# Pooling sums by one scan, gate banks emptied at once, GpSimd out of the last two LayerNorms, statistics matmuls placed later

### What is the reference?

```python
h = x @ w_in                       # (B, T, 4608)
...
y_a = a_bg * causal_depthwise_conv(a_cg * a_v, conv_a_w, conv_a_b) * silu(a_z)
...
u_b = causal_depthwise_conv(b_v * sigmoid(b_g), conv_b_w, conv_b_b)   # width 31
y_b = silu(layer_norm(u_b, ln_b_g, ln_b_b)) * silu(b_z)
...
# group g of 4: trailing mean over POOL_WINDOWS[g] = (2, 4, 8, 16) positions, minus the token
mean = (cs_g - cs_shift) / count
p = (mean - uf[..., sl]) @ pool_w[g] + pool_b[g]
y_c = p * pool_scale * silu(c_z)
...
out = concatenate([y_a, y_b, y_c], axis=-1) @ w_out
return layer_norm(ALPHA * x + out, ln_g, ln_b)
```

### What does the change do?

The 1 to 4 adds of a pooling chain become one running scan, s[t] = s[t-1] + u[t] - u[t-w], started from a small reduction over the 16 positions before the tile; the window of 2 becomes one subtraction of a halved input. Two chains may run at once. The silu gate of mixer C leaves its bank in a generator of its own, started when its matmuls end; the scratch buffers that C shares with A are taken when A is done. The wait before the two pairs of squared-statistics matmuls grows by 1.5 us on the modelled clock. At the end, the last chunk but one has both affine steps on VectorE, full width, and the six chunks before it have both on GpSimd.

```diff
...
         def new_cu():
-            return take((Z_UB, Z_CU, Z_CU + 2112)[rot("cu", 3)], F32, 528, 2)
+            i = rot("cu", 3)
+            if i == 2:
+                yield lambda: a_left[0] == 0
+            return (yield from take((Z_CU, Z_CU + 2112, Z_UB)[i], F32, 528, 2))
+
+        a_left = [0]
...
             f = yield from square(1)
-            yield f
+            yield f + 1.5
             yield lambda: spare(2)
...
             f = yield from square(3)
-            yield f
+            yield f + 1.5
             sqmm(2)
             f = sqmm(3)
             lnb_busy[0] = False
...
                 S["sA"] = yield from take((Z_SA, Z_SA + 2048, Z_SG + 2048)[ia], F32, N)
+                a_left[0] -= 1
                 f = act(cA.ap, ua.ap[:, d:d + N], AF.Identity, ua.res + [R_par[li]], cA.res, scale=pcol(li, g, 0), bias=pcol(li, g, 3))
...
+            a_left[0] += 1
             S["v"] = group(u, 12 + 4 * g, i0, M, last)
             spawn(S["v"][1], path())
...
                 Pu, _ = S["u"]
-                f = act(cu.ap[:, 16:16 + M], Pu.ap[:, 0:M], AF.Copy, Pu.res, cu.res[1:], psum=True)
+                w = POOL_W[g]
+                sc = 0.5 if w == 2 else None
+                ic = rot("c", 2)
+                first = blk == 0 and t == 0
+                if w > 2 and not first:
+                    P.add("dve", lambda e: e.tensor_reduce(out=ini_t[:, ic, 0:1], in_=cu.ap[:, 16 - w:16], axis=AX.X, op=ALU.add),
+                          reads=cu.res[:1], writes=[R_ini[ic]], cost=0.2)
+                f = act(cu.ap[:, 16:16 + M], Pu.ap[:, 0:M], AF.Copy, Pu.res, cu.res[1:], scale=sc, psum=True)
                 if not last:
                     nu = yield from new_cu()
-                    act(nu.ap[:, 0:16], Pu.ap[:, M - 16:M], AF.Copy, Pu.res, nu.res[:1], psum=True)
+                    act(nu.ap[:, 0:16], Pu.ap[:, M - 16:M], AF.Copy, Pu.res, nu.res[:1], scale=sc, psum=True)
                     bufs[("cu", u, i, t + 1)] = nu
                 elif blk == 0:
-                    act(tC_t[:, g, :], Pu.ap[:, M - 16:M], AF.Copy, Pu.res, [R_tC[g]], psum=True)
+                    act(tC_t[:, g, :], Pu.ap[:, M - 16:M], AF.Copy, Pu.res, [R_tC[g]], scale=sc, psum=True)
                 Pu.free()
                 yield f
-                yield lambda: not chain_busy[0]
-                chain_busy[0] = True
-                ic = rot("c", 2)
-                lv = []
-                for k in range(2):
-                    lv.append((yield from take(Z_LV + 2112 * k, F32, 528)))
-                src, sh, lo = cu, 1, 1
-                for lev in range(g + 1):
-                    dst = lv[lev % 2]
-                    a = 16 + d if lev == g else lo
-                    f = tt("dve", dst.ap[:, a:16 + M], src.ap[:, a:16 + M], src.ap[:, a - sh:16 + M - sh], ALU.add, src.res, dst.res)
-                    src = dst
-                    sh *= 2
-                    lo += sh
-                    if lev < g:
-                        yield f
-                if blk == 0 and t == 0:
-                    c0 = 16 + HALO - i0
-                    tt("dve", src.ap[:, c0:c0 + 16], src.ap[:, c0:c0 + 16], corr_t[:, g, :], ALU.mult, src.res + [R_corr], src.res)
-                dpl = yield from take(Z_DPL + 1024 * ic, BF16, N)
-                f = stt(dpl.ap, src.ap[:, 16 + d:16 + M], 1.0 / POOL_W[g], cu.ap[:, 16 + d:16 + M], ALU.mult, ALU.subtract,
-                        src.res + cu.res, dpl.res)
-                for b in lv:
-                    b.free()
+                body = slice(16 + d, 16 + M)
+                if w == 2 and not first:
+                    yield lambda: a_left[0] == 0
+                    dpl = yield from take(Z_DPL + 1024 * ic, BF16, N)
+                    f = tt("dve", dpl.ap, cu.ap[:, 15 + d:15 + M], cu.ap[:, body], ALU.subtract, cu.res, dpl.res)
+                else:
+                    sm = yield from take(Z_LV + 2112 * ic, F32, 528)
+                    if w == 2:
+                        f = tt("dve", sm.ap[:, body], cu.ap[:, body], cu.ap[:, 15 + d:15 + M], ALU.add, cu.res, sm.res)
+                    else:
+                        ini = 0.0 if first else ini_t[:, ic, 0:1]
+                        f = P.add("dve", lambda e: e.tensor_tensor_scan(
+                            out=sm.ap[:, 16:16 + M], data0=cu.ap[:, 16:16 + M], data1=cu.ap[:, 16 - w:16 + M - w], initial=ini,
+                            op0=ALU.add, op1=ALU.subtract), reads=cu.res + [R_ini[ic]], writes=sm.res,
+                            cost=0.15 + M * 0.0021, port=True).fin
+                    yield f
+                    if first:
+                        c0 = 16 + HALO - i0
+                        tt("dve", sm.ap[:, c0:c0 + 16], sm.ap[:, c0:c0 + 16], corr_t[:, g, :], ALU.mult, sm.res + [R_corr], sm.res)
+                    yield lambda: a_left[0] == 0
+                    dpl = yield from take(Z_DPL + 1024 * ic, BF16, N)
+                    if w == 2:
+                        f = stt(dpl.ap, cu.ap[:, body], -2.0, sm.ap[:, body], ALU.mult, ALU.add, sm.res + cu.res, dpl.res)
+                    else:
+                        f = stt(dpl.ap, sm.ap[:, body], 1.0 / w, cu.ap[:, body], ALU.mult, ALU.subtract, sm.res + cu.res, dpl.res)
+                    sm.free()
                 cu.free()
-                chain_busy[0] = False
-                sC = yield from take(Z_SC + 1024 * ic, BF16, N)
-                yield lambda: "z" in S
-                Pz, fz = S["z"]
-                yield fz
-                act(sC.ap, Pz.ap[:, 0:N], AF.Silu, Pz.res, sC.res, psum=True)
-                Pz.free()
+                yield lambda: "sC" in S
+                sC = S["sC"]
                 yield f + 2.0
                 Pp = yield from new_bank()
                 o = P.add("pe", lambda e: e.matmul(Pp.ap[:, 0:N], lhsT=pw_t[:, li, g, :], rhs=dpl.ap, start=True, stop=True),
@@ -921,11 +936,18 @@
                 sC.free()
                 y_done(u, 8 + g, t)
 
+            def gz():
+                yield lambda: a_left[0] == 0
+                sC = yield from take(Z_SC + 1024 * rot("sC", 3), BF16, N)
+                act(sC.ap, Pz.ap[:, 0:N], AF.Silu, Pz.res, sC.res, psum=True)
+                Pz.free()
+                S["sC"] = sC
+
             S["u"] = group(u, 28 + 2 * i, i0, M, last)
             spawn(S["u"][1], path())
-            S["z"] = group(u, 28 + 2 * i + 1, tok0, N, last)
-
-        chain_busy = [False]
...
                 elif lastc:
                     f = max(f, scale(slice(0, 512)))
+                elif nextlast:
+                    f = max(f, scale(full))
...
                     store("sp", b)
                     return
+                elif nextlast:
+                    f = shift(full)
                 else:
                     P.add("dve", lambda e: e.tensor_scalar(out=mv_t[0:n, pp, 3:4], in0=mv_t[0:n, pp, 0:1],
                                                            scalar1=mv_t[0:n, pp, 2:3], scalar2=-1.0, op0=ALU.mult, op1=ALU.mult),
                           reads=[R_mv[pp]], writes=[R_mv[pp]], cost=0.2)
                     f = act(Rt, Rt, AF.Identity, Rr + [R_mv[pp]], Rr, scale=mv_t[0:n, pp, 2:3], bias=mv_t[0:n, pp, 3:4])
                     yield f
-                    if s == len(chunks) - 2:
-                        a, b = slice(0, 512), slice(512, 1024)
-                        f = tt("dve", Rt[:, b], Rt[:, b], lnbc_t[0:n, 0, b], ALU.mult, [Rr[1], R_lnbc], [Rr[1]])
-                        f = max(f, tt("pool", Rt[:, a], Rt[:, a], lnbc_t[0:n, 0, a], ALU.mult, [Rr[0], R_lnbc], [Rr[0]]))
-                        yield f
-                        tt("pool", Rt[:, b], Rt[:, b], lnbc_t[0:n, 1, b], ALU.add, [Rr[1], R_lnbc], [Rr[1]])
-                        f = tt("pool", Rt[:, a], Rt[:, a], lnbc_t[0:n, 1, a], ALU.add, [Rr[0], R_lnbc], [Rr[0]])
-                        yield f
-                        store("sp", full)
-                        return
                     f = tt("pool", Rt, Rt, lnbc_t[0:n, 0, :], ALU.mult, Rr + [R_lnbc], Rr)
                     yield f
-                    f = tt("dve", Rt, Rt, lnbc_t[0:n, 1, :], ALU.add, Rr + [R_lnbc], Rr)
+                    f = tt("pool", Rt, Rt, lnbc_t[0:n, 1, :], ALU.add, Rr + [R_lnbc], Rr)
...
```

More of the change, by code:

```diff
@@ L10 @@
 ALU = mybir.AluOpType
+AX = mybir.AxisListType
 D_MODEL = 1024
@@ L338, in build_nc @@
     Z_SC = Z_SG + 2048
+    assert Z_SC + 3 * 1024 <= Z_UA + 2 * 2056
     assert Z_Q + 2 * 2048 <= Z_UB
@@ L365, in build_nc @@
         tC_t = sb("tailC", [128, 4, 16], F32)
+        ini_t = sb("ini", [128, 2, 1], F32)
         st_t = sb("stt", [128, 2, 2, 6], F32)
@@ L388, in build_nc @@
         R_ps = mk("ps", 7)
+        R_ini = mk("ini", 2)
         R_x1 = mk("x1_", NBLK * 8)
@@ L588, in build_nc @@
         bufs = {}
-        ctr = {"ua0": 0, "a0": 0, "sg": 0, "ub": 0, "U": 0, "a": 0, "ua": 0, "cu": 0, "c": 0, "X": 0, "sq": 0}
+        ctr = {"sC": 0, "ua0": 0, "a0": 0, "sg": 0, "ub": 0, "U": 0, "a": 0, "ua": 0, "cu": 0, "c": 0, "X": 0, "sq": 0}
```

(7 more changed lines are left out.)

### What did one profiled run look like?

The page is one execution under the profiler, slowest core; times in us unless marked ns, Lnnn a source line. Parts: engine busy times, 40 slices in busy tenths (PEclk is TensorE's granted clock), DMA queues, the critical chain, the costliest instruction groups (busy, mean ns, idle before and its releaser), DMA issues.

```text
span 824.7 us, 16248 instructions; the slowest of 8 cores (820.3 to 824.7 us)
## 1 busy us (share of the span) xinstructions
PE 778.2 (94%) x5208; PEld 405.8 (49%) x5208; DVE 527.3 (64%) x816; ACT 397.9 (48%) x648; POOL 299.6 (36%) x377
## 2 busy tenths in 40 slices
PE   3899999879999999999999989999999999999992
PEld 1566666544444444445555556766444444444440
DVE  1221369886655678487655647968756647888685
ACT  0222475345555695244555568535534448544421
POOL 3120168455101135437111026734610114772443
PEclk9999999999999999999999999999999999999997
DMA  8988879976666665554765679894457676440022
GB/s 120 159 149 157 190 102 165 142 103 123 174 171 143 164 147 64 80 77 66 170 158 122 166 136 190 127 135 63 76 159 182 149 188 179 65 74 3 1 103 102
DMA packets 59314, 104.01 MB, mean 126 GB/s; under 512 B 7232, under 2 KB 28224, under 8 KB 58720
## 3 DMA queue, kind: packets, MB, share of 16 engines
q0 software_dynamic: 29088, 61.26, 45.5%
q1 hardware_dynamic: 30144, 41.72, 17.4%
HBM read 116.52 MB, written 16.78 MB: 162 GB/s over the span
## 4 chain that ended last, share of the span: by engine, by line
PE 80%; DVE 8%; DMA 5%; issue 4%; ACT 1%; SPq 1%; DVEq 0%; POOL 0%; ACTq 0%; POOLq 0%
PE ps L528 50%; PE ps L1001 20%; PE ps L676 7%; DVE mem L558 5%; DMA mem<-mem 3%; DVE mem L563 1%; DMA w4s<-w 1%; ACT mem L554 1%; PE pT L1099 1%; PE ps L706 1%; DVE xT L563 1%; PE ps L720 1%; DMA wrg<-w_in_r 1%; PE ps L909 0%; SPq L646 0%
## 5 line engine op out<-in xcount | busy, mean ns | idle before, releaser
L528 PE MATMUL ps<-xT,wrg 128*128 128x512 bf16 (+6 forms) x2880 | 533.0, 340 | 22.8 <-DMA xT<-xint 14.9
L528 PEld LDWEIGHTS ps<-xT,wrg 128*128 128x128 bf16 x2880 | 277.8, 98 | 255.5 <-issue 40.0
L554 ACT ACTIVATE mem<-ps 128x512 f32<-128x512 f32 (+13 forms) x284 | 131.3, 485 | 146.5 <-PE ps L528 105.5
L1001 PE MATMUL ps<-wo,yb 128*128 128x512 bf16 (+1 forms) x792 | 184.2, 379 | 0.0
L558 POOL TENSOR_TENSOR yb<-mem 128x512 bf16<-128x512 f32 (+3 forms) x120 | 128.5, 1078 | 152.8 <-ACT mem L554 73.6
L492 POOL DMA_DIRECT2D wrg<-w_in_r x144 | 80.2, 560 | 210.0 <-PE ps L528 142.7
L554 ACT ACT_TABLE_LOAD x72 | 92.4, 1283 | 74.8 <-DVE mv L1039 44.5
L1001 PEld LDWEIGHTS ps<-wo,yb 128*128 128x128 bf16 (+1 forms) x792 | 77.1, 98 | 89.8 <-issue 2.1
L558 DVE TENSOR_TENSOR mem<-mem 128x512 f32<-128x512 f32 (+11 forms) x140 | 104.0, 749 | 17.9 <-POOL mem L558 5.7
L554 ACT ACTIVATE mem<-mem,par 128x512 f32<-128x512 f32 (+3 forms) x80 | 57.4, 728 | 83.9 <-DVE mem L558 74.2
L563 DVE SCALAR_TENSOR_TENSOR Rb<-Rb,ps 128x512 f32<-128x512 f32 (+1 forms) x60 | 41.0, 684 | 69.2 <-PE ps L1001 69.2
(11 more groups left out here) (54 smaller groups left out, 329.3 us busy)
## 6 DMA issues: line engine op xcount, KB each, us to landing
wrg<-w_in_r POOLq DMA_DIRECT2D x144, 256.0 KB, 5.7
mem<-mem SPq DMA_DIRECT2D x64, 135.0 KB, 3.8
Rb<-xin SPq DMA_DIRECT2D x16, 512.0 KB, 5.8
x1s<-Rb POOLq DMA_DIRECT2D x16, 512.0 KB, 3.4
Rb<-x1s SPq DMA_DIRECT2D x13, 512.0 KB, 5.0
mem<-mem SPq DMA_DIRECT2D x64, 103.0 KB, 5.2
wo<-w_out_r POOLq DMA_DIRECT2D x24, 256.0 KB, 9.4
out<-Rb POOLq DMA_DIRECT2D x8, 512.0 KB, 4.1
```

Source lines behind the costliest of these rows:

```text
L528: o = P.add("pe", lambda e, kk=kk: e.matmul(bk.ap[:, 0:N], lhsT=wrg_t[:, s, kk, :], rhs=xT(kk, tok0, N), start=(kk == 0), stop=(kk == 7)), ...
L554: return P.add("act", lambda e: e.activation(out=out, in_=in_, func=func, **kw), reads=reads, writes=writes, cost=cost).fin
L1001: o = P.add("pe", lambda e: e.matmul(Po.ap[0:n, :], lhsT=yb_t[:, ec, off:off + n], rhs=wo_t[:, ec, h * 512:(h + 1) * 512], start=(idx == 0 ...
```

### How fast was the old version?

| | |
|---|---|
| time, median of 3 runs | 825.28 us (824.86 to 825.67) |
| profiled execution, its own time | 826.23 us |
| span of its slowest core | 824.7 us |
| TensorE matmul busy | 778.2 us, 94% |
| VectorE busy | 527.3 us, 64% |
| ScalarE busy | 397.9 us, 48% |
| GpSimd busy | 299.6 us, 36% |
| chain that ended last | PE 80%, DVE 8%, DMA 5%, issue 4% |

### What happened to the run time?

Run time went down by 1.4%.

| | before | after |
|---|---|---|
| time, median | 825.47 us (824.86 to 826.52) | 813.95 us (813.28 to 815.22) |
| ratio, 95% interval | | 0.9861 (0.9844 to 0.9878) |
| span of the slowest core in the profile | 824.7 us | 811.5 us |
| TensorE, VectorE, ScalarE, GpSimd busy | 778.2, 527.3, 397.9, 299.6 us | 777.0, 491.1, 393.2, 305.1 us |

The account below looks back on a forecast made before the run. The prediction took TensorE to bound the kernel, with only its gaps to win: 825.3 less 5 (first pooling stage), 1 (third unit's), 2 (statistics matmuls) and 0.5 (end) gives about 817 us, range 812 to 822.

Parts of the forecast that it names:

- The frame: Whole kernel: TensorE's matmuls are busy 778.2 of 824.7 us, so only its gaps can be won.
- the tail: Behind the last matmul, about 16 us: affine steps about even, the last chunk but one's store leaves earlier, worth 0.5 us.
- at the end VectorE sets the path: End of the kernel: the last chunk's four halves on VectorE run to 816.6 us, GpSimd works to 815.2 us.
- the gate held its bank until its chain's sums were done: First unit's pooling stage: the gate's bank waited behind up to four adds of 0.65 us; now it waits for none.
- the forecast's bounds of 0.6 to 1.9 us: Pooling chains: a scan's cost, with no row measured, bounded by one add below and three above.
- the 5 us forecast: First unit's pooling stage, 120 to 200 us: 5 of TensorE's 7.6 us idle counted as won.
- The later pooling stages: Third unit's pooling stage: 1 us of 1.7 us counted as won; no term for the fourth unit's.
- The statistics matmuls: Later statistics matmuls: half of a 3.3 us wait and perhaps the loss from a 0.96 clock, 2 us together.
- the 1.5 us shift should take half of it: Later statistics matmuls: placing them 1.5 us later should take half of one 3.3 us wait.
- The way to the other side: Scan costs three adds or more, GpSimd's added step delays final stores 3 us: 828 us; chance of slower 0.06.

### Why was the prediction right in sum and wrong in its parts?

The forecast was 817 us in a range of 812 to 822; the changed kernel took 813.95 us, 11.5 us less than before (ratio 0.9861, 0.9844 to 0.9878). The frame held: TensorE is the bound, its matmuls are as busy as before (777.0 against 778.2 us), and the gain lies in its gaps and behind its last matmul. The parts did not.

**The main cause is two things.** One is the scan, which shortens VectorE's chain in the pooling stages: with the shifted adds put back, one chain at a time, and all else kept, the kernel took 823.2 us where the kernel before took 823.1 us (ratio 1.0006, 0.9994 to 1.0019). The other is that GpSimd no longer works at the end: with the ends of the LayerNorms put back and all else kept, it took 817.8 us, ratio 0.9931. The two losses, 1.45% and 0.70%, add up to more than the whole 1.4%, although the tail stays short (10.5 us) with the adds put back: the adds cost more among the other edits than they did in the kernel before (from 100 to 200 us TensorE lost 13.3 us with them, 11.9 us before). So the 1.45% is what the scan is worth in this kernel, and what it would have won alone is open. On the median core of one profiled execution the adds cost 7.9 us of TensorE's time (its whole time over nine executions is about 9 us longer) and the tail 5.1 us.

**The tail was sized 0.5 us and was 5.1 us.** The step that failed is "at the end VectorE sets the path": the prediction took VectorE's last step and the store behind it for the end. The end was GpSimd's: its closing drain, the instruction with which the program's block ends on each engine, lasts 9.23 us beyond its last operation, and the program's final barrier waits for it. Before, GpSimd's last step stood 6.25 us behind the last matmul, so the drain was over 15.5 us behind it, while the last store had landed at 11.2 us. With GpSimd out of the last two chunks its drain is over at 8.1 us and the store ends the program, at 10.4 us. So 4.3 us are the drain's, which the prediction left out, and 0.8 us the store's, which it had at 0.5. VectorE's chain became no shorter at all: 8.1 us against 7.7. The sign could have been read in the profile of before: VectorE's last step ended at 816.6 us and the span at 824.7 us, 8 us for a store whose like lands in 2 to 3 us of its issue, and SyncE stood 4.5 us at the closing barrier.

**The pooling stage: right place, wrong mechanism, and part of it given back.** The step that failed is "the gate held its bank until its chain's sums were done", which named the silu gate's late reading of its PSUM bank as what TensorE waited for: with the gate put back behind the chain and the scans kept, the kernel took 813.1 us (ratio 0.9878, 0.9863 to 0.9893), and no wait on a bank came back; with the gate kept early and the adds put back, the waits did. What stalled TensorE was ScalarE, which stood 14.2 us, in nine waits, behind the operation that ends VectorE's chain, because its next copy writes one of three input buffers, which the chain still reads, with the banks to be emptied queued behind it. The shorter chain removed that, not the second chain: with one chain at a time and scans the kernel took 812.2 us (0.9869). The scan came within the forecast's bounds of 0.6 to 1.9 us in its median, 1.28 us, though its slowest took 2.0 us.

TensorE's waits for other engines in the first unit's pooling stage, 6.9 us on the core profiled before, went (no core has more than 0.2 us of them left), more than the 5 us forecast. But TensorE then reached the next input tile early, and the load of that tile had hardly moved (issued at 174.6 us, before at 175.4). TensorE idled 4.05 us there on the slowest core, and on five of eight cores the granted clock was at its lower level, 1.2 GHz, for 3.4 us or more between 160 and 200 us, where it was full on all cores before. Net, TensorE lost 2.4 us less from 100 to 200 us. With the load placed 10 us earlier that wait vanished, that loss fell by another 3.8 us (1.6 us of it lost again where layer two begins), and the time to 810.2 us (ratio 0.9842, 0.9823 to 0.9860). The prediction asked what the change frees, and not who would arrive early because of it.

**The later pooling stages were undersized.** The third unit's was to win 1 us and won 2.6 us with the work around it; the fourth's was left out and won 1.7 us.

**The statistics matmuls: right sum, wrong credit.** The later matmuls of the channel statistics were to win 2 us by being placed 1.5 us later, half of a 3.3 us wait and perhaps the clock's loss behind it. Where layer two begins TensorE lost 5.2 us before and 2.8 us after, about what was forecast, and the lower clock is gone there: 3.4 us at 1.2 GHz on four of eight cores before, on none after. But with the 1.5 us lag taken out the loss stayed at 2.9 us, no core fell to the lower clock there, and the time was 812.5 us (0.9871). So the step "the 1.5 us shift should take half of it" failed. Other parts of the change reordered that seam; which one is open.

**The way to the other side** named a scan of three adds and GpSimd's added step holding back the last stores. Neither came: GpSimd worked up to 799.8 us and was done before the last matmul.

So the parts that were forecast sum to 8.5 us; the median core gained 13.7 us and the time 11.5 us. That the time fell into the range at all is in part luck: too much for the first pooling stage and far too little for the tail partly cancelled.

### What carries over to other kernels?

Look at what stands between the last visible instruction and the end of the span: an engine whose closing drain is long (GpSimd's took 9.2 us beyond its last work here) should get its last work early, even at the price of more work on another; here that was worth 0.70%. When TensorE waits for ScalarE, ask what ScalarE waits for; here the order of ScalarE's instructions carried VectorE's delay to banks that had nothing to do with it. And when a stage becomes shorter, move the loads behind it forward too, or the gain turns into a wait for data.

### What did the runs show of the hardware that was not expected?

GpSimd's closing drain ends 9.23 us after its last operation on all eight cores of all eight kernels traced here, whether that operation was 6.25 us behind the last matmul or 1.0 to 1.2 us before its end; TensorE's took 4.1 us, SyncE's 7 ns. What it does in that time no run here shows. The Trainium skill, "VectorE: DVE Perf Modes", section "The DRAIN you can't avoid", calls the drains of the program's preamble and postamble about 12 ns on all five engines. If these closing drains are among them, SyncE's row is near that, GpSimd's and TensorE's are not, and the measurement decides.

A full-width scalar_tensor_tensor on VectorE took 3.14 us when it began beside two steps of GpSimd (4.85 us the pair) and ended 1.1 us after them, and 1.28 us without GpSimd, both in the last chunk but one. The Trainium skill, "GPSIMD Engine Reference", section "1. Specifications", says that GpSimd shares its SBUF interfaces with VectorE, with contention from VectorE's instructions that have two inputs in SBUF; these two rows agree.
